# Three of the last block's eight output rows move from VectorE to GpSimd

**Profiler page.** One profiled execution on the slowest core, in us unless ns is written; L12 is line 12 of the kernel. 1 busy time (PEld: TensorE's weight loads), 2 busy tenths in 40 slices (PEclk: granted clock), 3 DMA queues, 4 the chain that ended last, 5 costly groups with the idle time before them and its releaser, 6 DMA issues.

```text
span 857.1 us, 14153 instructions; the slowest of 8 cores (851.9 to 857.1 us)
## 1 busy us (share of the span) xinstructions
PE 824.7 (96%) x4920; PEld 816.5 (95%) x4920; DVE 370.8 (43%) x689; ACT 245.6 (29%) x493; POOL 141.1 (16%) x199
## 2 busy tenths in 40 slices
PE   3899999999999999999999999999999999999994
PEld 3789999999999999999999999999999999999994
DVE  1237858662222322122776968773222222211236
ACT  3432336531110011125552326641111001111232
POOL 2003000620000000004400101450000000000342
PEclk9889999999999999999999999999999999999997
DMA  8519736654434544349439964562332353342605
GB/s 251 163 46 329 172 111 204 213 168 148 148 102 135 179 151 148 132 123 321 162 108 327 277 176 148 197 197 77 120 132 75 129 180 125 122 148 73 199 20 202
DMA packets 33716, 138.02 MB, mean 161 GB/s; under 512 B 3936, under 2 KB 14624, under 8 KB 24544
## 3 DMA queue, kind: packets, MB, share of 16 engines
q0 software_dynamic: 18352, 104.41, 37.8%
q1 hardware_dynamic: 15008, 31.92, 12.4%
q10 hardware_dynamic: 288, 0.79, 0.2%
HBM read 118.88 MB, written 10.03 MB: 150 GB/s over the span
## 4 chain that ended last, share of the span: by engine, by line
PE 90%; DMA 5%; DVE 2%; issue 1%; ACT 1%; POOL 0%; DVEq 0%; ACTq 0%; POOLq 0%; SPq 0%
PE ps L349 77%; PE ps L368 5%; PE ps L384 5%; DMA cbuf<-shist_in 2%; DMA wsl<-w 1%; PE ps L329 1%; DMA xin<-xT 1%; DMA X<-xT 1%; DVE X L682 1%; ACT L471 0%; PE ps L397 0%; PE ps L393 0%; DVE yfT L752 0%; ACT sq L493 0%; DVE hT L675 0%
## 5 line engine op out<-in xcount | busy, mean ns | idle before, releaser
L349 PE MATMUL ps<-hT,wsl 128*128 128x384 f32 (+1 forms) x2976 | 505.8, 330 | 7.2 <-DVE hT L675 6.0
L349 PEld LDWEIGHTS ps<-hT,wsl 128*128 128x128 f32 x2976 | 496.9, 191 | 12.9 <-issue 12.1
L349 PE MATMUL ps<-yfT,wsl 128*128 128x384 f32 (+1 forms) x1176 | 193.4, 324 | 1.3 <-DMA wsl<-w 1.3
L349 PEld LDWEIGHTS ps<-yfT,wsl 128*128 128x128 f32 x1176 | 191.2, 188 | 1.5 <-issue 1.5
L822 DVE TENSOR_TENSOR yfT<-ps,tmp 128x384 fp32r<-128x384 f32 (+1 forms) x132 | 70.5, 535 | 260.7 <-PE ps L349 257.5
L640 ACT ACTIVATE tmp<-ps 128x384 f32<-128x384 f32 (+1 forms) x132 | 62.2, 475 | 358.7 <-PE ps L349 358.6
L983 POOL DMA_DIRECT2D wsl<-w x69 | 38.2, 554 | 478.7 <-PE ps L349 478.7
L828 DVE TENSOR_TENSOR X<-X,ps 128x384 f32<-128x384 f32 (+1 forms) x96 | 50.5, 531 | 108.3 <-PE ps L349 80.4
L493 ACT ACTIVATE sq<-X 128x384 fp32r<-128x384 f32 (+1 forms) x96 | 47.1, 505 | 72.1 <-DVE X L828 49.0
L1028 POOL TENSOR_TENSOR cvp<-cvp,sq 128x384 f32<-128x384 f32 (+1 forms) x48 | 48.0, 1008 | 28.0 <-ACT sq L493 26.1
L983 POOL DMA_DIRECT2D wsl<-wd x28 | 14.9, 532 | 170.6 <-PE ps L349 170.6
(11 more groups left out here) (59 smaller groups left out, 439.2 us busy)
## 6 DMA issues: line engine op xcount, KB each, us to landing
wsl<-w POOLq DMA_DIRECT2D x69, 1024.0 KB, 6.3
wsl<-wd POOLq DMA_DIRECT2D x28, 704.0 KB, 4.6
X<-xT SPq DMA_DIRECT2D x10, 768.0 KB, 8.5
xin<-xT SPq DMA_DIRECT2D x6, 768.0 KB, 13.9
yT<-X SPq DMA_DIRECT2D x10, 384.0 KB, 2.4
xin<-xT POOLq DMA_DIRECT2D x4, 768.0 KB, 18.8
yT<-X SPq DMA_DIRECT2D x4, 768.0 KB, 11.7
hT<-wd POOLq DMA_DIRECT2D x4, 704.0 KB, 11.2
```

The source lines that it names most:

```text
L349: mm = e.matmul(ps[:, k, 0:n1 - n0], weights[:, (kc * mw + m) * 128:(kc * mw + m + 1) * 128], src(bi, kc), start=(kc == 0), stop=(kc == kc ...
```

**Timings so far.**

| | before |
|---|---|
| time, median of 3 runs | 857.99 us |
| profiled execution, its own time | 858.79 us |
| its span, slowest core | 857.1 us (cores: 851.9 to 857.1) |
| TensorE busy | 824.7 us, 96% |
| VectorE busy | 370.8 us, 43% |
| ScalarE busy | 245.6 us, 29% |
| GpSimd busy | 141.1 us, 16% |

**Reference program.**

```python
def rmsnorm(x, g):
    r = xf * lax.rsqrt(jnp.mean(xf * xf, axis=-1, keepdims=True) + EPS)
    return r * g
...
    # layer: x -> norm, projection, two convolution heads, w_out, residual
    h2 = rmsnorm(x, g_ffn)
    f = silu(h2 @ w_gate) * (h2 @ w_up)
    x = x + f @ w_down
...
y_prompt = rmsnorm(xp, g_final)
y_sample = rmsnorm(xs, g_final)
```

**Modification.** VectorE multiplies rows 3 to 7 of the last block only. GpSimd takes rows 0 to 2: each is multiplied by its gain, in place in X, after one of the additions of squares (dc 3, 4, 5 of the last block), once ScalarE has squared that row; and after all additions, when the reciprocal root is there, it is multiplied by it. Each store waits for both of its rows, as they can come from two engines.

```diff
+ON_POOL = 3
...
+    + ["xgain_done", "op_done"]
...
             for n in range(4, 8):
                 apply_out(NG - 1, 1, n)
-            for dc in range(8):
+            for dc in range(ON_POOL, 8):
                 apply_out(NG - 1, NB - 1, dc)
...
         def store_end(e, w, after, bi, h):
+            w.wait_ge(*after("o", NG - 1, bi, 2 * h))
             w.wait_ge(*after("o", NG - 1, bi, 2 * h + 1))
...
             for dc, bi in END_UNITS:
                 if 1 <= dc <= 6:
                     add_square(NG - 1, "fin", dc, bi)
+                if bi == NB - 1 and 3 <= dc < 3 + ON_POOL:
+                    k = dc - 3
+                    w.wait_ge(*after("sq", NG - 1, "fin", k, bi))
+                    e.tensor_scalar(row(X, NG - 1, bi, k), row(X, NG - 1, bi, k), pc(P_GFIN + k), 1.0, ALU.mult, ALU.mult).then_inc(
+                        sem["xgain_done"], hit("xgain_done", ("xgain", k)))
+            n0, n1 = GROUPS[NG - 1][3][NB - 1]
+            w.wait_ge(*after("rstd", NG - 1, "fin", NB - 1))
+            for k in range(ON_POOL):
+                w.wait_ge(*after("xgain", k))
+                e.tensor_tensor(row(X, NG - 1, NB - 1, k), row(X, NG - 1, NB - 1, k), bcf[:, n0:n1], ALU.mult).then_inc(
+                    sem["op_done"], hit("op_done", ("o", NG - 1, NB - 1, k)))
```

**Predicted.** The prediction took the kernel's end to be bound by a tail, finally four stores ending near 857 us. VectorE's 1.6 us saving would only queue, a later first store adding 0.0 to +0.4: 858.2 us, 8 times in 10 between 857.2 and 859.2.

**Outcome.** Run time stayed within half a per cent, up by 0.44%.

The kernel became slower: the ratio of the times is 1.0044, with a 95% interval of 1.0031 to 1.0057, which is 3.8 us (2.7 to 4.9) on 858. The medians are 857.8 us before (9 runs) and 861.4 us after (7 runs). The forecast was 858.2 us and no change.

A forecast was written before the change was run, and what follows sets the result against it.

The forecast's parts named there:

- The end is set by the stores: At the kernel's end: the last four stores, 1.57 MB, need 4.0 us at 386 to 399 GB/s and set the end.
- VectorE loses three products, so rows 6 and 7 are ready 1.6 us earlier: Last block: three products of 0.535 us leave VectorE, so rows 6 and 7 are ready at 851.6 instead of 853.2 us.
- Rows 0 to 3 are ready 0.4 us later: Last block: GpSimd's products make rows 0 and 1 ready at 850.4 instead of 850.0, rows 2 and 3 at 851.5 instead of 851.1.
- GpSimd's multiplications by the gain fit between its additions: Before the last statistic: one row fits between additions, of which one comes about every 1.9 us at 1.0 us each.
- The stores are a train at full rate: Last four stores: they run without a gap; a first store 0.4 us later moves all, an earlier last row only queues.
- the sum: Net change at the kernel's end: 0.0 to +0.4 us, not -1.6; all 1.6 us come off if the train isn't the limit.

**Why the prediction was wrong.**

The forecast was 858.2 us and no measurable change; the kernel became 0.44% slower (0.31 to 0.57%), 3.8 us.

The main cause is GpSimd's closing drain. Every engine ends its program with a drain, an instruction that waits for what the engine still has in hand, and the program ends when all five are through. GpSimd's closing one was over 8.09 us after its last operation, on every core of every trace that has it, whatever that operation was. Before the change the last operation was an addition of squares that ended 1.2 us ahead of the last matmul; the drain was over 6.9 us behind the matmul, hidden under stores that were done at 9.7 to 10.0. The change put a product there that ended 5.02 us behind the matmul: 5.02 + 8.09 + 0.23 = 13.34 us, where the program had ended at 9.96. That is 3.4 us. The kernel before with nothing added but one multiplication of one column on GpSimd, late, was as slow within the intervals (ratio 1.0044, ended 14.7 us behind the matmul). The change built without GpSimd's closing drain had no loss (0.9990, 0.9979 to 1.0000).

The steps of the prediction, one by one:

- The end is set by the stores. This is the step that failed. It held for the kernel before, and was carried over to the changed one without asking what else must be done before the program ends. The trace of before had the answer: on the line where the engines close, GpSimd's drain takes 9.2 us and is over at 853.9, only 2.9 us ahead of the last store (856.85). GpSimd's slack had to be counted to the end of its drain, not to the end of its work; by its work it seemed to have 11 us. The Trainium skill, page "VectorE: DVE Perf Modes", section "The DRAIN you can't avoid", says that the drains that the runtime puts around a kernel take about 12 ns on all five engines. The closing drains here are others, on a line of the kernel itself, and that figure can't be taken for them: SyncE's took 7 to 13 ns, but GpSimd's 9,214 and 11,447 ns.
- VectorE loses three products, so rows 6 and 7 are ready 1.6 us earlier. This failed too. They were ready 0.8 us later: 7.02 us after the last matmul instead of 6.23. A product of VectorE that meets one of GpSimd took up to 1.37 us instead of 0.61, and GpSimd's 1.30 instead of 0.99. With GpSimd doing one row alone, VectorE still ended 0.2 us later than before (6.44). Whichever starts later waits: where GpSimd's product had started 0.03 us ahead it took 0.99 us and VectorE's 1.37, and with one row on GpSimd, where VectorE's had started 0.11 us ahead, GpSimd's took 1.35. The Trainium skill, page "SBUF — State Buffer", section "Who interferes with whom", says that a VectorE instruction with two inputs in SBUF contends with a GpSimd instruction that reads SBUF, and that the loser waits the whole instruction out. The trace agrees, both kinds of product being of that sort. Eleven products took VectorE 8.28 us, 2.4 more than 11 x 0.535; it was spared three, worth 1.6.
- Rows 0 to 3 are ready 0.4 us later, as GpSimd takes 1.0 to 1.1 us a row. About right for rows 0 and 1: their store was issued 3.84 us after the last matmul instead of 3.49. For rows 2 and 3 it was too little, 5.15 instead of 4.19, as GpSimd's second and third product took 1.3 us.
- GpSimd's multiplications by the gain fit between its additions and don't delay the statistic. Right: the last matmul ended 0.56 us behind the last square (0.55 before), the root came 1.29 us after the matmul in both, and with only these left on GpSimd there was no loss (0.9986).
- The stores are a train at full rate, so an earlier last row only queues, and the sum is 0.0 to +0.4 us. This wasn't put to the test: in no run did VectorE end more than 0.05 us earlier than before. The last row came 0.8 us later and the bulk of the train came later with it: all but the last 16 store packets were done 8.98 to 8.99 us after the last matmul, before 8.29 to 8.35, and in the traces of all six kernels 1.8 to 2.1 us after the last store was issued. The stores were done no later than before all the same (9.6 to 9.75 us against 9.7 to 10.0), as the few packets that had straggled behind the bulk before did so no longer (see the last section). Without the drain the sum would have been about -0.1 us, just outside its bounds. That it comes so near to the forecast is luck: rows that came 0.8 us late, where 1.6 us early was expected, were made good by the missing stragglers.

So the loss is the drain, and the last rows came no earlier because the two engines collide; whether the rate of the stores would have swallowed a gain there stays open. Part of the collision sits inside the loss: without it GpSimd's three products would have taken 3 x 0.99 = 2.97 us instead of 3.52, and the end would have come about 0.55 us earlier (an estimate from these durations).

**What to carry to other kernels.**

Before moving work to an engine that seems idle at the end, look at the line where the engines close their programs: here GpSimd had to do its last operation over 8 us before the last store landed, or it set the end, be it one column. And price an idle engine by what it costs its neighbour: VectorE was spared 1.6 us of products and lost 2.4 us to the collisions. GpSimd's early multiplications by the gain did no harm; late work put on another engine wasn't tried. Building the changed kernel without GpSimd's closing drain took the loss away, but brought no gain clear of the noise.

**What the runs showed of the hardware.**

- GpSimd's closing drain was over 8.09 us after the end of its last operation on all 40 cores of five traces, after a product of 128x384 elements, an addition or a multiplication of one column. Where it came last (24 cores of three traces) the program ended 0.23 us later. VectorE's was over within 0.06 us, ScalarE's took 0.12 to 0.16 us. It isn't GpSimd's drain as such: the one at the start of the program, behind four memsets, took 0.18 to 0.19 us and was over 0.05 us after them in every trace. Why the closing one takes so long, after which of GpSimd's work in between, wasn't tried.
- A multiplication of one column took GpSimd 1.00 us, beside products of VectorE; as a product of 384 columns by a gain took 0.58 us alone and 1.00 beside VectorE, most of it looks like waiting, but that wasn't tried by itself.
- In the kernel before, all but the last 16 store packets were done 8.29 to 8.35 us after the last matmul on every core, and the last of the rest, mostly a chain of 3,072-byte packets 0.12 us apart, only at 9.13 to 9.52. A fetch of instructions of 8,192 bytes lay between the last four stores there (4.6 to 5.1 us after the last matmul); in the changed kernel it lay ahead of them (1.1 to 1.5 us), the bulk was done at 8.98 to 8.99 and the last packet at 9.13 to 9.18. That the fetch makes the stragglers is not shown, and can't be all: with only the gains on GpSimd the fetch lay ahead of the stores as well (1.1 to 1.6 us), and still the last packet was done at 8.69 to 9.36, 0.5 to 1.1 us behind the bulk (8.19 to 8.29).
